# Other addresses for small tiles: the input operands of the large matmuls move relative to the weights

## The diff under test

Eleven small tiles are allocated earlier: seven (320 bytes of each partition) ahead of `nhi`, two (64 bytes) ahead of `hhi`, two (384 bytes) ahead of `yhi`. No instruction differs but for addresses. Modulo 512 bytes, `nhi` and `nlo` go from 192 to 0, `hhi` and `hlo` from 192 to 64, `yhi` and `ylo` from 192 to 448; the weights stay at 0.

```diff
         pw = sb("pw", [P, 2, S + 8])
+        gate_h = sb("gate_h", [P, 2, DC])
+        sinks = sb("sinks", [P, 16])
+        sinks_neg = sb("sinks_neg", [P, 16])
+        nm = sb("nm", [P, 4, 2])
+        den = sb("den", [P, 4, 2])
+        esink = sb("esink", [P, 4, 2])
+        rden = sb("rden", [P, 4, 2])
         nhi = sb("nhi", [P, DC, S], F32R)
         nlo = sb("nlo", [P, DC, S], F32R)
...
         xo = sb("xo", [P, 2, D])
+        junk = sb("junk", [P, 8])
+        fss = sb("fss", [P, 2, 4])
         hhi = sb("hhi", [P, 2, S], F32R)
         hlo = sb("hlo", [P, 2, S], F32R)
...
         alibi = sb("alibi", [P, 2, SW])
+        mod = sb("mod", [P, 72])
+        coefA = sb("coefA", [P, 3, DC])
         yhi = sb("yhi", [P, DC, S], F32R)
         ylo = sb("ylo", [P, DC, S], F32R)
...
```

More of the change, by code:

```diff
@@ L239, in build @@
         cpad = sb("cpad", [P, DC, 32])
[L240 to L243, removed]
         fgain = sb("fgain", [P, D])
         tiny = sb("tiny", [P, 4])
-        junk = sb("junk", [P, 8])
         norm_cols = sb("norm_cols", [P, 3, DC])
@@ L249, in build @@
         select = sb("select", [P, 4])
[L250 to L255, removed]
         fst = sb("fst", [P, 3, 2])
```

## The computation

```python
n = modulate(rmsnorm(h, g_ffn1), sh1, sc1)
h = h + 0.5 * gt1 * (silu(n @ w1_gate) * (n @ w1_up)) @ w1_down    # feed-forward, width 2816
n = modulate(rmsnorm(h, g_mix), sh2, sc2)
h = h + gt2 * (concat([pool(u), attention(q, k, v)]) @ w_out)       # u, q, k, v = split(n @ w_in)
n = modulate(rmsnorm(h, g_ffn2), sh3, sc3)
h = h + 0.5 * gt3 * swiglu(n, w2_gate, w2_up, w2_down)
for i in range(2):                                                  # second block: two gated attentions
    q, k, v, z = split_proj(rmsnorm_2(h, norm_g[i]), w_in_2[i])
    h = h + (attention_i(q, k, v) * silu(z)) @ w_out_2[i]
return rmsnorm_2(h, final_g)
```

## Baseline

| | before |
|---|---|
| time, median of 3 runs (range) | 728.33 us (727.64 to 734.17) |
| profiled execution: its own time, its span | 728.04 us, 726.1 us |
| busy: TensorE, weight loads, VectorE, ScalarE, GpSimd | 96%, 90%, 68%, 51%, 11% |
| chain that ended last: TensorE, VectorE, ScalarE, DMA | 82%, 10%, 4%, 2% |
| DMA | 152.60 MB, mean 210 GB/s |
| first feed-forward, 36 to 200 us | TensorE busy 164.00 of 164.00 us, clock 0.99, DMA share 0.95, 341 GB/s |
| the same, 40 to 60 us | DMA share 1.04, 381 GB/s |
| second feed-forward, 325 to 496 us | TensorE busy 171.00 of 171.00 us, clock 1.00, DMA share 0.58, 191 GB/s |
| window attention, 515 to 600 us | TensorE busy 83.52 of 85.00 us, VectorE busy 74.14 us, DMA share 0.39 |
| causal attention and end, 600 to 726 us | TensorE busy 119.14 of 126.00 us, VectorE busy 87.50 us, DMA share 0.33 |

### Its profile

The page is one execution under the profiler, slowest core; times in us unless marked ns, Lnnn a source line. Parts: engine busy times, 40 slices in busy tenths (PEclk is TensorE's granted clock), DMA queues, the critical chain, the costliest instruction groups (busy, mean ns, idle before and its releaser), DMA issues.

```text
span 726.1 us, 14287 instructions
## 1 busy us (share of the span) xinstructions
PE 695.9 (96%) x5964; PEld 652.5 (90%) x5964; DVE 492.0 (68%) x746; ACT 368.6 (51%) x567; POOL 78.1 (11%) x73
## 2 busy tenths in 40 slices
PE   5599999999998999989999999999999999999996
PEld 4299999999997998879999999998988889988896
DVE  2479789877876456576454454457889978778843
ACT  4254334334355356556434434437666677666643
POOL 0000066000001770000000000002400004000000
PEclk9799999999999999999999999999999999999998
DMA  9999999999965683265665655653533335353301
GB/s 337 382 374 327 331 371 325 346 327 329 333 236 175 227 297 115 89 232 174 201 204 177 211 190 175 203 199 117 170 121 117 116 117 174 123 169 117 116 1 59
DMA packets 104293, 152.60 MB, mean 210 GB/s; under 512 B 2616, under 2 KB 88380, under 8 KB 104124
## 3 DMA queue, kind: packets, MB, share of 16 engines
q1 hardware_dynamic: 103876, 151.48, 60.8%
q10 hardware_dynamic: 376, 0.55, 0.2%
HBM read 150.97 MB, written 1.05 MB: 209 GB/s over the span
## 4 chain that ended last, share of the span: by engine, by line
PE 82%; DVE 10%; ACT 4%; DMA 2%; issue 1%; SPq 0%; ACTq 0%; DVEq 0%
PE acc L1402 12%; PE sc L1402 11%; PE sc L1404 11%; PE sc L1403 11%; PE acc L1404 11%; PE acc L1403 11%; DVE wlo L940 3%; DMA ada<-in_w_ada_dram 2%; PE acc L1705 1%; PE acc L1507 1%; ACT whi L613 1%; PE acc L1706 1%; PE acc L1707 1%; PE acc L1509 1%; PE acc L1508 1%; DVE nlo L988 1%
## 5 line engine op out<-in xcount | busy, mean ns | idle before, releaser
L940 DVE TENSOR_TENSOR wlo<-raw,whi 128x2048 fp32r<-128x2048 f32 x105 | 243.4, 2320 | 106.0 <-ACT whi L613 105.7
L613 ACT ACTIVATE whi<-raw 128x2048 fp32r<-128x2048 f32 x105 | 200.2, 1910 | 70.0 <-PE sc L1404 57.6
L1402 PE MATMUL sc<-nhi,whi 128*128 128x256 f32 x704 | 195.4, 278 | 3.2 <-DVE nlo L1361 1.6
L1404 PE MATMUL sc<-nhi,wlo 128*128 128x256 f32 x704 | 195.1, 277 | 0.0
L1403 PE MATMUL sc<-nlo,whi 128*128 128x256 f32 x704 | 195.0, 277 | 0.0
L1402 PEld LDWEIGHTS sc<-nhi,whi 128*128 128x128 f32 x704 | 132.9, 189 | 3.7 <-issue 3.7
L1403 PEld LDWEIGHTS sc<-nlo,whi 128*128 128x128 f32 x704 | 132.9, 189 | 0.0
L1404 PEld LDWEIGHTS sc<-nhi,wlo 128*128 128x128 f32 x704 | 132.9, 189 | 0.0
L1402 PE MATMUL acc<-nhi,whi 128*128 128x256 f32 x376 | 110.3, 293 | 3.3 <-DVE nlo L981 2.2
L1404 PE MATMUL acc<-nhi,wlo 128*128 128x256 f32 x376 | 105.3, 280 | 0.0
L1403 PE MATMUL acc<-nlo,whi 128*128 128x256 f32 x376 | 105.2, 280 | 0.0
(11 more groups left out here) (248 smaller groups left out, 1104.0 us busy)
## 6 DMA issues: line engine op xcount, KB each, us to landing
ada<-in_w_ada_dram SPq DMA_DIRECT2D x23, 1024.0 KB, 7.6
raw<-in_w_gate_dram SPq DMA_DIRECT2D x22, 1024.0 KB, 5.4
raw<-in_w_up_dram SPq DMA_DIRECT2D x22, 1024.0 KB, 6.0
raw<-in_w_down_dram SPq DMA_DIRECT2D x22, 1024.0 KB, 4.9
raw<-in_w_out_dram SPq DMA_DIRECT2D x12, 1024.0 KB, 4.9
raw<-in_w_in_b_dram SPq DMA_DIRECT2D x10, 1024.0 KB, 5.3
xo<-in_w_ada_dram SPq DMA_DIRECT2D x9, 1024.0 KB, 7.5
raw<-in_w_in_a_dram SPq DMA_DIRECT2D x9, 1024.0 KB, 5.2
```

The lines of the kernel that those rows point to most:

```text
L613: nc.scalar.activation(whi[:, u % NS], raw[:, u % NS], ACT.Copy).then_inc(hi_done, 1)
L940: nc.vector.tensor_tensor(wlo[:, u % NS], raw[:, u % NS], whi[:, u % NS].bitcast(F32), ALU.subtract).then_inc(lo_done, 1)
L1402: mm(to, stat_hi, mov_hi, start=first, stop=False, skip_group_check=True)
L1404: return mm(to, stat_lo, mov_hi, start=False, stop=last, skip_group_check=True)
```

## Expected

TensorE, with 82% of the chain of waits, was taken as the bound. The feed-forwards' 18.8 us and half of the mixers' net 6 us made 22 us off, taken as 20: 708 us, range 699 to 736.

## On the chip

| | before | after |
|---|---|---|
| median of 10 runs each (range) | 731.38 us (727.64 to 742.05) | 748.87 us (748.12 to 751.22) |
| profiled execution, its span | 728.04 us, 726.1 us | 749.88 us, 747.9 us |

A forecast was written before the change was run, and what follows sets the result against it.

The forecast's parts named there:

- TensorE's distance from start to start bounds the feed-forwards: Both feed-forwards: TensorE never idles, only the distance between matmul starts can change, and 18.8 us are passed on in full.
- the difference between 113.3 ns (activations moving, offset 192) and 117.9 ns (weights moving, offset 320): Matmuls of like shape, type and clock: the 4.6 ns were read as an effect of the offset between the operands.
- the turned products: Matmuls with the weights moving, about 110 triples at 117.9 ns, offset 320: forecast to gain some 3 us.
- a straight line through the two points: Matmul distance against offset, from 113.3 ns at 192 and 117.9 at 320: estimated 106.5 at 0, 108.7 at 64, 122.4 at 448.
- the mixers' outputs would lose 4.4 us: In the mixers, 160 triples on their outputs were to lose 9.1 ns a matmul, 4.4 us.
- The other side that was named: Operand reads collide worst at equal starts: at least 4.6 ns over 3,240 and 960 matmuls, 19 us more; slower by over 1%: 0.24.

## Review

### Why the prediction was wrong

The forecast was a gain, from 728 to 708 us; the kernel went to 748.87 us, from a median of 731.38 us.

The main cause of the outcome: the distance between the starts of TensorE's matmuls depends on the offset, in bytes, between the tile of the activations and the tile of the weights, and it is longest, in every stretch seen, where the two lie at 0 or 256 off each other. The change put the normalised input, the operand of most matmuls, on 0, and its distance went from 113.3 to 120.0 ns; the inner activations went to 64, and theirs from 113.3 to 117.8 ns. In the feed-forwards, where TensorE is busy throughout, 2,112 and 960 matmuls at these distances are 18.4 us, of 21.8 us between the two profiled executions. With the weight tiles moved so that the input stood at 192 again, at the very addresses that the change gave it, the distance went back to 113.3 ns and the kernel to 735.50 us, beside a median of 736.10 us for the kernel before on that chip. With the input alone on 0, it took 746.16 us on that chip.

- *That TensorE's distance from start to start bounds the feed-forwards, and that any change of it is passed on in full:* right. They lengthened by 9.7 and 9.1 us, against 9.2 us for the matmuls of each, and the DMA share of 0.53 in the second one shows that transfers had no part in it.
- *That the difference between 113.3 ns (activations moving, offset 192) and 117.9 ns (weights moving, offset 320) was an effect of the offset, so that the two can carry a line:* the step that failed. The offset does count, and 320 does go with 117.8 ns, with activations moving as well. But 117.8 ns is a distance that 192 can hold too: the kernel before, profiled again without a change, took 735.61 us with one feed-forward at 113.3 and the other at 117.8 ns. So the gap between the two numbers was no measure of 128 bytes. The first trace already showed it, in a projection of the pooled attention, activations moving, offset 192 as everywhere. Two starts of it in the timeline of the kernel before:

```profile
249.62 0.28 PE L1402 MATMUL acc<-nhi,whi 128*128 128x256 f32 x1
...
254.57 0.28 PE L1402 MATMUL acc<-nhi,whi 128*128 128x256 f32 x1
```

  Fourteen triples (a triple is the three matmuls of one block of weights) in 4.95 us, 117.9 ns: the number of the turned products, those with the weights moving, without the turning and without another offset. Counted from the weights to the activations whichever of them moves, the two points of the line even lie at the same 192 bytes; and ten distances of turned products in that trace (704.75 to 705.88 us) stand at 113.0 ns. Which count holds for the turned products is not settled.
- *That a straight line through the two points gives 106.5 ns at offset 0, 108.7 at 64 and 122.4 at 448:* wrong at all three. The runs showed 120.0, 117.8, and, at 448, both 113.3 and 117.8 ns (after the change nine triples on `yhi` from 604.28 to 607.34 us take 3.06 us, and twelve from 619.69 to 623.93 us take 4.24 us). Nor is there a slope: with activations moving, distances repeat after 256 bytes (120.0 ns at 0 and at 256, 117.8 ns at 64 and at 320).
- *That the turned products gain some 3 us:* they gained nothing; fourteen triples on the mixers' outputs took 4.95 us before and after, and those on the input went from 117.9 to 120.0 ns.
- *That the mixers' outputs would lose 4.4 us:* not seen, since 448 behaves as 192 does.
- *The other side that was named, a collision that is worst where both reads start at the same place, 747 us:* that is what came in time and in direction, 21.8 us between the profiled executions against 19 us. That the sizes are so near is partly luck: the sum took at least 4.6 ns for every matmul alike, and the runs showed 6.67 ns for those on the input and 4.45 ns for those on the inner activations of the feed-forwards. Its reason is half shown. The offset between weights and activations is the cause; that two reads of SBUF collide there is a possible reading, but no profile shows such a stall, and "worst at the same place" is not the whole rule, as the input at 256 took the same 120.0 ns as at 0.

What decides, at an offset of 192, which of the two distances a stretch takes is open, and no run tried it. It holds for a whole feed-forward (in the unchanged kernel, the down products of the feed-forward at 117.8 ns stood at that too: twelve triples from 481.80 to 486.04 us), and differs between executions of the same kernel. It need not be chance alone: on the chip of the trials none of 25 executions of the kernel before was near the 728 us that go with 113.3 ns in both feed-forwards, while all ten with the weight tiles moved as well, the input again at 192, took 733.75 to 736.55 us, near the 734.44 us of the profiled one, in which the input stood at 113.3 ns in both.

The gap between the medians, 17.5 us, is smaller than the 21.8 us between the profiled executions, because the runs of before are a mixture: the profiled one had both feed-forwards at 113.3 ns, and each one at 117.8 ns adds about 7 us (6.75 us between two executions of the unchanged kernel, in the second feed-forward).

### What to carry to other kernels

Read the distance between starts of matmuls in every stage before a slope is drawn from two of them; a second value at the same setting, which the same trace may hold, ends the theory at no cost. When a kernel is bound by dense float32r matmuls (f32 in the rows of the profile) with a new weight block each, where its operand tiles lie relative to one another is a setting to measure like any other: here it was worth some 18 us of 750, without one instruction changed. And when times of an unchanged kernel fall into groups with equal gaps, profile one of each group before comparing medians.

### What the runs showed of the hardware that was not expected

For pairs of weight load and 256-column float32r matmul in an unbroken stretch, at a granted clock of 2.4 GHz (1.00), the distance from start to start took only a few values:

| offset to the weights, bytes | distance | seen with |
|---|---|---|
| 0 and 256 | 120.0 ns | normalised input (0, 256; moving and turned), inner activations (256) |
| 64 and 320 | 117.8 ns | inner activations (64, 320), turned products (64, and 320 but for short stretches at 113 ns) |
| 128 and 384 | 118.7 ns, in one place 119.8 ns | mixers' outputs (94 distances in 11.16 us at 128 and at 384), turned products (118.7 ns at 384; at 128 two blocks at 119.8 ns) |
| 192 and 448 | 113.3 or 117.8 ns | all operands at 192, mixers' outputs at 448 |

The offset is that of the moving operand, counted from the stationary one. The same moving activations gave the same distance at offsets 256 bytes apart: the input at 0 and 256, the inner activations at 64 and 320, the mixers' outputs at 128 and 384. So for them the period is 256 bytes and not the 512 by which the offsets were counted; for the turned products it is not shown.

The timeline has every one of these stretches with TensorE busy and no wait before its matmuls, and still their starts are 113.3 to 120.0 ns apart by address. The Trainium skill, page "TensorE: Matmul & The Clock Gate", section "Step-by-step: what each phase is for", says that TensorE reads SBUF through "two independent read ports", one for the streaming operand and one for the weights, and its page "SBUF — State Buffer", section "SBUF: two separate sides", that TensorE never waits on anyone there. These runs do not fit the idea that addresses are then of no account: the same matmuls cost 113.3 or 120.0 ns by the offset of the two operands. The first of these pages, section "Back-to-back issue gap", gives 256 / 2.4 + 2.5 ns, an estimate of 109.2 ns, for the isolated gap, with no budget for weight loads; the smallest distance that whole products held here, with their weight loads, is 113.3 ns.
